# Dilated attention and MoE step on one core: the solo turn takes its token rows from its own table column, and the table's last products move into it

### Which function is being tuned?

```python
def _moe(h, w_router, b_router, w_gate, b_gate, w_up, b_up, w_down, b_down):
    ...
    logits = jnp.einsum('nd,de->ne', xt.astype(jnp.float32), w_router.astype(jnp.float32)) + b_router.astype(jnp.float32)
    top_v, top_i = lax.top_k(logits, TOP_K)
    gates = jax.nn.softmax(top_v, axis=-1)
    ...
    def expert_block(args):
        xblk, e = args
        g = xblk @ w_gate[e] + b_gate[e]
        u = xblk @ w_up[e] + b_up[e]
        g = jnp.minimum(g, SWIGLU_LIMIT)
        u = jnp.clip(u, -SWIGLU_LIMIT, SWIGLU_LIMIT)
        act = (u + 1) * g * jax.nn.sigmoid(SWIGLU_ALPHA * g)
        return act @ w_down[e] + b_down[e]
    ...
    y = jax.ops.segment_sum(yb.astype(jnp.float32) * row_g[:, None], row_tok, num_segments=N + 1)[:N]
```

### What does the change do?

A one-column copy of the table is made for turn 0 alone: as soon as `posm`, `sel` and `G` are there, three DVE operations write column 1 of `place` and `gate_of` from the column of expert 0, and the one-hot columns and the bias selector of turn 0 follow from them (`own[:, 0:1]` comes from the identity matrix ahead of the table). The gather of turn 0 then stands on TensorE ahead of the product that makes the expert numbers. The nine products that make all places move into turn 0, between its gate and up matrices, into one PSUM bank, and DVE takes them from there after its first clip of the turn. ScalarE's two copies of turn 0 move ahead of its wait for the expert numbers; the product `order` gets another PSUM place. The code between the first moved wait and these places on TensorE only changes its position.

```diff
         sums = view(o, 2); o += 2
+        at_first = view(o, 3, 1); o += 3
         back = view(o, NB); o += NB
...
-        PLACE_BANK = (5, 1, 4)
+        PLACE_BANK = 2
...
-            te.wait_ge(selected, 1)
...
-            step(mm(ps[0:NEXP, 3, 0:TURNS], c_free[0:TURNS, :].to_broadcast([TURNS, NEXP]), order[0:TURNS, :], True, True), order_made)
-
-            te.wait_ge(gs_ready, 1)
-            for t, (t0, tn) in enumerate(TOK_TILES):
-                last = tr(ps[0:NEXP, 4, t0:t0 + tn], gs[0:tn, t, :], ident[0:tn, 0:tn])
-            step(last, gsT_made)
-
-            te.wait_ge(own_ready, 2)
-            mm(ps[0:1, 0, 0:TURNS], c_part[0:NEXP, :], own2[0:NEXP, 0:TURNS], True, True)
-            step(mm(ps[0:1, 0, 64:64 + TURNS], ones[0:NEXP, 0:1], starts[0:NEXP, :], True, True), blk_made)
-
-            te.wait_ge(gates_T, 1)
-            te.wait_ge(gsT_ready, 1)
-            for t, (t0, tn) in enumerate(TOK_TILES):
-                mm(ps[0:tn, PLACE_BANK[t], 0:NB], gsT[0:NEXP, t0:t0 + tn], own2[0:NEXP, :], True, False)
-                mm(ps[0:tn, PLACE_BANK[t], 0:NB], ones[0:NEXP, 0:tn], back[0:NEXP, :], False, True)
-                last = mm(ps[0:tn, PLACE_BANK[t], 256:256 + NB], GT[0:NEXP, t0:t0 + tn], own2[0:NEXP, :], True, True)
-                step(last, places_T)
...
+            te.wait_ge(selected, 1)
...
+            te.wait_ge(free_ready, 1)
+            step(mm(ps[0:NEXP, 7, 128:128 + TURNS], c_free[0:TURNS, :].to_broadcast([TURNS, NEXP]), order[0:TURNS, :], True, True), order_made)
+
+            te.wait_ge(gs_ready, 1)
+            for t, (t0, tn) in enumerate(TOK_TILES):
+                last = tr(ps[0:NEXP, 4, t0:t0 + tn], gs[0:tn, t, :], ident[0:tn, 0:tn])
+            step(last, gsT_made)
+
             for i in units(0):
                 gather(0, i)
+
+            te.wait_ge(own_ready, 2)
+            mm(ps[0:1, 0, 0:TURNS], c_part[0:NEXP, :], own2[0:NEXP, 0:TURNS], True, True)
+            step(mm(ps[0:1, 0, 64:64 + TURNS], ones[0:NEXP, 0:1], starts[0:NEXP, :], True, True), blk_made)
+
             for i in units(0):
                 gather_T(0, i)
+
+            def places():
+
+                te.wait_ge(gsT_ready, 1)
+                for t, (t0, tn) in enumerate(TOK_TILES):
+                    c = 2 * NB * t
+                    mm(ps[0:tn, PLACE_BANK, c:c + NB], gsT[0:NEXP, t0:t0 + tn], own2[0:NEXP, :], True, False)
+                    mm(ps[0:tn, PLACE_BANK, c:c + NB], ones[0:NEXP, 0:tn], back[0:NEXP, :], False, True)
+                    last = mm(ps[0:tn, PLACE_BANK, c + NB:c + 2 * NB], GT[0:NEXP, t0:t0 + tn], own2[0:NEXP, :], True, True)
+                    step(last, places_T)
 
             def turn(b, last=False):
 
...
                 take_wait()
                 if isinstance(b, int) and b < SOLO:
                     te.wait_ge(first_in, 16 * EXP_PIECES)
+                    te.wait_ge(gates_T, 1)
                 biases(b)
                 for u, pieces in enumerate((GATE, UP)):
                     for j, i in stage_order(b, pieces):
                         piece(b, j, i, xe, 2 * u)
                     if isinstance(b, int) and b == 0:
+                        if u == 0:
+                            places()
                         bias_sums(u)
                     else:
                         combine(b - 1, u)
...
+            go(TT(own[:, 0:1], ident[:, 2 * NEXP + RESIDENT:2 * NEXP + RESIDENT + 1], ident[:, 3 * NEXP + RESIDENT:3 * NEXP + RESIDENT + 1], ALU.add))
...
+            def one_hot(b):
...
+            def spread(b):
+
+                at = own[:, b:b + 1] if isinstance(b, int) else own[:, ds(b, 1)]
+                ve.tensor_copy(own_b, at.to_broadcast([P, ROWS])).then_inc(own_spread, 1)
+
...
             go(ve.tensor_scalar(c_free[0:TURNS, :], ps[0:TURNS, 6, 0:1], -1.0, c_open[0:TURNS, :], ALU.mult, ALU.add), free_ready)
+
+            r = RESIDENT
+            go(ve.scalar_tensor_tensor(at_first, posm[:, :, r:r + 1], 1.0, sel[:, :, r:r + 1], ALU.add, ALU.mult))
+            go(ve.tensor_scalar(place[:, :, 1:2], at_first, -1.0, None, ALU.add))
+            go(ve.tensor_copy(gate_of[:, :, 1:2], G[:, :, r:r + 1]))
+            one_hot(0)
+            spread(0)
+
             go(ve.scalar_tensor_tensor(own2[0:NEXP, TURNS:NB], iota[0:NEXP, 0:TURNS], c_end[0:NEXP, :], own1[0:NEXP, :],
                                        ALU.is_lt, ALU.mult))
             go(ve.tensor_scalar(c_rows[0:NEXP, :], c_first[0:NEXP, :], float(ROWS), None, ALU.mult))
             go(ve.tensor_scalar(back[0:NEXP, TURNS:NB], own2[0:NEXP, TURNS:NB], c_rows[0:NEXP, :], None, ALU.mult))
             ve.wait_ge(order_made, 1)
-            go(ve.tensor_scalar(again[0:NEXP, :], ps[0:NEXP, 3, 0:TURNS], c_again[0:NEXP, :], None, ALU.is_equal))
-            go(ve.scalar_tensor_tensor(own2[0:NEXP, 0:TURNS], ps[0:NEXP, 3, 0:TURNS], c_light[0:NEXP, :], starts[0:NEXP, :],
+            go(ve.tensor_scalar(again[0:NEXP, :], ps[0:NEXP, 7, 128:128 + TURNS], c_again[0:NEXP, :], None, ALU.is_equal))
+            go(ve.scalar_tensor_tensor(own2[0:NEXP, 0:TURNS], ps[0:NEXP, 7, 128:128 + TURNS], c_light[0:NEXP, :], starts[0:NEXP, :],
                                        ALU.is_equal, ALU.add))
             go(TT(own2[0:NEXP, 0:TURNS], own2[0:NEXP, 0:TURNS], again[0:NEXP, :], ALU.add), own_ready)
             go(ve.tensor_scalar(back[0:NEXP, 0:TURNS], again[0:NEXP, :], c_back[0:NEXP, :], None, ALU.mult), own_ready)
...
             for i in range(PAIR):
                 for u in range(2):
                     go(ve.tensor_copy(own[(2 * i + u) * NEXP:(2 * i + u + 1) * NEXP, :], own2[0:NEXP, TURNS * i:TURNS * (i + 1)]))
-            for t, (t0, tn) in enumerate(TOK_TILES):
-                ve.wait_ge(places_T, t + 1)
-                go(TT(place[0:tn, t, :].rearrange("p (t o) -> p o t", o=PAIR), ps[0:tn, PLACE_BANK[t], 0:NB].rearrange(
-                    "p (o t) -> p o t", o=PAIR), less[0:tn, :].rearrange("p (o t) -> p o t", o=PAIR), ALU.subtract))
-                go(ve.tensor_copy(gate_of[0:tn, t, :].rearrange("p (t o) -> p o t", o=PAIR),
-                                  ps[0:tn, PLACE_BANK[t], 256:256 + NB].rearrange("p (o t) -> p o t", o=PAIR)))
...
+            def take_places():
+
+                for t, (t0, tn) in enumerate(TOK_TILES):
+                    c = 2 * NB * t
+                    ve.wait_ge(places_T, 3)
+                    go(TT(place[0:tn, t, :].rearrange("p (t o) -> p o t", o=PAIR), ps[0:tn, PLACE_BANK, c:c + NB].rearrange(
+                        "p (o t) -> p o t", o=PAIR), less[0:tn, :].rearrange("p (o t) -> p o t", o=PAIR), ALU.subtract))
+                    go(ve.tensor_copy(gate_of[0:tn, t, :].rearrange("p (t o) -> p o t", o=PAIR),
+                                      ps[0:tn, PLACE_BANK, c + NB:c + 2 * NB].rearrange("p (o t) -> p o t", o=PAIR)))
 
             def gated_rows(b):
 
...
             def turn(b, last=False):
 
                 first = isinstance(b, int) and b == 0
-                if not last:
+                if not last and not first:
                     ve.wait_ge(x_made, before(b) + len(units(b)))
                     one_hot(b + 1)
                 for i in units(b):
                     ve.wait_ge(piece_used[i], HALVES * (b if i else stream(b)) + 8)
                     ve.tensor_scalar(tg[i], ps[:, i, 0:256], LIMIT, None, ALU.min).then_inc(g_clipped, 1)
+                if first:
+                    take_places()
+                    ve.wait_ge(x_made, before(b) + len(units(b)))
+                    one_hot(b + 1)
                 for i in units(b):
                     ve.wait_ge(g_sig, done(b, i))
                     TT(sg[i], sg[i], tg[i], ALU.mult).then_inc(glu, 1)
...
                 if not last:
                     spread(b + 1)
 
-            spread(0)
-            one_hot(0)
...
             se.wait_ge(gsT_made, 1)
             copy(gsT[0:NEXP, :], ps[0:NEXP, 4, 0:NT], gsT_ready)
 
+            def copy_rows(b, i):
+                se.wait_ge(x_made, done(b, i))
+                if (not isinstance(b, int) or b > 0) and i in units(b - 1):
+                    se.wait_ge(hotg_ready, done(b - 1, i))
+                se.copy(xrows[i], ps[:, 2 + i, 0:GW]).then_inc(x_copied_rows, 1)
+
+            def copy_x(b, i):
+                se.wait_ge(xT_made, done(b, i))
+                se.copy(xe[i], ps[:, 2 + i, 0:256]).then_inc(xe_ready, 1)
+
+            for i in units(0):
+                copy_rows(0, i)
+            for i in units(0):
+                copy_x(0, i)
+
             def where_to(n):
 
                 t = pair_turn(n)
...
-            for i in units(0):
-                copy_rows(0, i)
-            for i in units(0):
-                copy_x(0, i)
             se.wait_ge(blk_ready, 2)
             for b in range(SOLO + 1):
                 turn(b)
```

More of the change, by code:

```diff
@@ L878, in _ @@
                     step(last, h2_T)
-            te.wait_ge(selected, 1)
-            for t, (t0, tn) in enumerate(TOK_TILES):
```

(46 more changed lines are left out.)

### What does the profiler show before the change?

How to read it: one execution, slowest core, us unless ns; L and a number is a source line. 1 busy time by engine, 2 the same in 40 slices (tenths; PEclk the granted TensorE clock), 3 DMA queues, 4 the chain that set the end, 5 groups by cost and what they waited for, 6 DMA issues and landing times.

```text
span 1438.8 us, 53457 instructions
## 1 busy us (share of the span) xinstructions
PE 1332.1 (93%) x20637; PEld 807.4 (56%) x20637; DVE 477.0 (33%) x1304; ACT 636.8 (44%) x1039; POOL 424.0 (29%) x420
## 2 busy tenths in 40 slices
PE   6998989988889999999999999999999999999995
PEld 3886466756545555555555555555555555555553
DVE  2321634543542323223232232322323223332233
ACT  2112443431215555555555554545555455554553
POOL 0001000001012444444444444444444444444441
PEclk9999899997979999999999999999999999999998
DMA  8975739985247999999999999999999999999993
GB/s 336 354 271 217 261 123 330 358 322 204 117 176 321 421 421 422 422 422 421 422 422 422 421 421 422 422 421 422 421 422 421 422 421 422 422 422 421 422 421 138
DMA packets 97547, 521.30 MB, mean 362 GB/s; under 512 B 9485, under 2 KB 26501, under 8 KB 42206
## 3 DMA queue, kind: packets, MB, share of 16 engines
q1 hardware_dynamic: 96206, 516.16, 88.8%
q0 software_dynamic: 1296, 4.49, 0.9%
HBM read 517.65 MB, written 2.97 MB: 362 GB/s over the span
## 4 chain that ended last, share of the span: by engine, by line
PE 45%; DMA 44%; DVE 3%; ACT 3%; issue 2%; SPq 2%; ACTq 0%; DVEq 0%; POOL 0%
PE ps L574 38%; DMA mem<-in_w_up 25%; DMA mem<-in_w_gate 16%; DMA mem<-in_cache_k 3%; ACT mem L1692 2%; PE ps L941 2%; PE ps L748 2%; PE ps L983 2%; SPq L421 1%; PE ps L589 0%; PE ps L723 0%; DMA mem<-in_x_sample 0%; DVE mem L1074 0%; DVE xT L1451 0%; DVE mem L1090 0%
## 5 line engine op out<-in xcount | busy, mean ns | idle before, releaser
L574 PE MATMUL ps<-mem,hT 128*32 128x256 f32 (+3 forms) x14800 | 882.6, 378 | 38.8 <-DMA mem<-in_w_up 33.1
L574 PEld LDWEIGHTS ps<-mem,hT 128*32 128x32 f32 (+2 forms) x14800 | 511.7, 117 | 396.2 <-DMA mem<-in_w_up 70.5
L540 POOL COPY mem<-mem 128x1024 f32 x396 | 413.0, 1043 | 665.6 <-PE ps L574 300.8
L1692 ACT COPY mem<-mem 128x1024 f32 x396 | 408.6, 1049 | 263.3 <-DMA mem<-in_w_down 110.8
L574 PE MATMUL ps<-mem 128*32 128x259 f32 (+9 forms) x4376 | 214.1, 353 | 15.8 <-ACT mem L1613 3.2
L1466 DVE TENSOR_SCALAR hT<-ps 128x256 f32<-128x256 f32 x67 | 28.5, 425 | 499.1 <-PE ps L574 499.1
L574 PEld LDWEIGHTS ps<-mem 128*32 128x32 f32 (+5 forms) x4376 | 119.3, 111 | 96.7 <-issue 52.6
L1451 DVE SCALAR_TENSOR_TENSOR xT<-ps,mods,xT 128x256 f32<-128x256 f32 x280 | 115.2, 470 | 0.0
L1511 ACT COPY mem<-ps 32x64 f32<-32x64 f32 (+7 forms) x94 | 32.1, 351 | 127.7 <-PE ps L574 100.8
L1737 ACT COPY hT<-ps 128x256 f32<-128x256 f32 x67 | 25.0, 372 | 127.8 <-PE ps L574 127.8
L574 PE MATMUL ps<-hT,mem 128*128 128x288 f32 (+1 forms) x240 | 63.1, 427 | 10.0 <-DVE hT L1327 5.6
(11 more groups left out here) (205 smaller groups left out, 704.5 us busy)
## 6 DMA issues: line engine op xcount, KB each, us to landing
mem<-in_w_up SPq DMA_DIRECT2D x136, 1024.0 KB, 10.9
mem<-in_w_down SPq DMA_DIRECT2D x136, 1024.0 KB, 13.1
mem<-in_w_gate SPq DMA_DIRECT2D x136, 1024.0 KB, 9.5
mem<-in_w_ada SPq DMA_DIRECT2D x24, 1024.0 KB, 8.7
mem<-in_cache_k SPq DMA_DIRECT2D x56, 384.0 KB, 6.8
mem<-in_cache_v SPq DMA_DIRECT2D x56, 384.0 KB, 5.0
mem<-in_w_in SPq DMA_DIRECT2D x12, 1024.0 KB, 12.1
mem<-in_w_out SPq DMA_DIRECT2D x4, 1024.0 KB, 8.5
```

The source lines that it names most:

```text
L540: pool.tensor_copy(mem[:, slot:slot + HALF], mem[:, ds(heavy * (stage_at[HOME[2 * j + 0]] - slot) + slot, HALF)]).then_inc(held_in[0], 1)
L574: return te.matmul(out, a, b, start=first, stop=last)
L1692: se.copy(mem[:, slot:slot + HALF], mem[:, ds(heavy * (stage_at[HOME[2 * j + 1]] - slot) + slot, HALF)]).then_inc(held_in[1], 1)
```

### How long did it take before?

| | before |
|---|---|
| median of 3 runs | 1440.26 us (1438.18 to 1443.58) |
| profiled execution, its own time | 1440.64 us |
| its span in the trace | 1438.8 us |
| busy share PE / PEld / DVE / ACT / POOL | 93% / 56% / 33% / 44% / 29% |
| DMA, mean over the span | 362 GB/s |
| chain that ended last | PE 45%, DMA 44%, DVE 3%, ACT 3%, issue 2%, SPq 2% |

### What was predicted before the run?

The prediction took the kernel as bound by the weight stream, which resumes with turn 1. An earlier solo turn minus the places inside it, 5.6 - 2.0 = 3.6 us, takes 1440.3 to 1436.7 us, between 1433.2 and 1440.6.

### What happened to the run time?

New time over old: 0.9969, so close to no change.

The changed kernel took 1436.91 us (median of 20 runs, 1431.81 to 1443.62) against 1441.71 us for the kernel before (20 runs, 1437.64 to 1447.55). The ratio is 0.9969, with a 95% interval of 0.9956 to 0.9982: 2.6 to 6.3 us less, 4.5 us in the middle. The profiled execution took 1438.79 us, its span is 1436.9 us.

The account below looks back on a forecast made before the run.

Parts of the forecast that it names:

- What sets the end: Start of turn 1 sets when the weight stream resumes; every microsecond won there should reach the end whole.
- The start of the turn: Solo turn on TensorE: start put at about 408.3 us instead of 413.90 us, 5.6 us earlier.
- The five DVE operations: Ahead of the solo turn's gather: 0.2 to 0.35 us each, about 1.2 us with gaps; gather starts near 403.7 us.
- The product for the expert numbers: On TensorE behind the gather: takes 0.5 us ahead of the transposes that lead to the solo turn.
- The places inside the turn: Places moved into the solo turn: 3.5 us of TensorE at the low clock before, about 2.0 us there.
- The later expert numbers: Expert numbers and first six transfers come some 2.4 us later, at no cost: over 10 us slack before turn 1.
- The way to the other side: Solo turn and stream: clock rises no earlier, places stretch the turn, expert numbers' 2.4 us carry through; about 1442 us.

### Why was the prediction right?

Times in this part count from the start of the DVE operation that makes the value which opens the table columns (`free_ready`), called the opening value. The resume is the start of the first `in_w_down` transfer after it, with which the weight stream is back at its full rate.

The main cause of the gain: the solo turn (turn 0, on the expert whose weights are already there) begins 5.65 us earlier, 6.08 us instead of 11.73 us after the opening value, because its rows are gathered before the expert numbers and the places of all turns are made. The weight stream, which is idle with full staging buffers until turn 1 uses them, therefore resumes 5.43 us earlier (32.08 us instead of 37.51 us), and the end follows the resume at a constant distance, 999.0 to 999.7 us in nine traces. The measured ratio of 0.9969 (0.9956 to 0.9982) is 4.5 us.

The forecast was a gain of 3.6 us, to 1436.7 us, and 1436.91 us were measured. That the two times lie within 0.2 us is luck: the forecast counted from 1440.3 us, the median of three runs, and 20 runs of the kernel before gave 1441.71 us. What can be judged is the gain, and its sum had one term missing.

**What sets the end.** The forecast said that every microsecond at the start of turn 1 reaches the end whole. It does, within what the runs resolve: with 40 products of 128 rows added to the solo turn the stream resumed 21.5 us later, and the kernel took 1456.73 us against 1436.91 us for the change alone.

**The start of the turn.** Forecast 5.6 us earlier, traces 5.65 us. The five DVE operations that make the turn's own columns were put at 1.2 us; the gather began 1.35 us after the start of the opening value, 1.1 us after its end, instead of 7.16 us. From the gather to the turn it took 4.73 us instead of 4.57 us. The product for the expert numbers behind the gather was named with 0.5 us ahead of the transposes, but the 5.6 us do not hold it (with it they would be 5.1 us). Leaving it out was right, though no reason was given: in the trace it ended at 409.79 us while ScalarE copied the gathered rows until 409.92 us, so it is hidden. With the places put back ahead of the turn, and the gather left early, the turn began at 9.38 us: 2.35 us of the 5.65 us are the earlier gather, 3.30 us the places out of the way.

**The places inside the turn.** Forecast to cost 2.0 us there. From the end of the gate matrix to the start of the up matrix TensorE took 4.08 us (415.56 to 419.64 us), against 2.13 us for the bias products alone before: 1.95 us. Ahead of the turn they cost 3.30 us, so the move is worth 1.35 us.

**The later expert numbers.** Forecast 2.4 us later at no cost. They came 2.1 us later, and with twelve DVE copies ahead of them, which put them off by 4.7 us more, the stream resumed only 0.36 us later.

**What the sum left out: the clock in the gate matrix.** The forecast priced the clock for the places and took the gate matrix at 4.95 us as it stood. That row of the kernel before was partly at the low clock (granted 0.50 until 417.6 us in its trace, 1.00 after, that is 1.2 and 2.4 GHz). In both traces of the changed kernel the clock was full from 5.2 or 5.3 us after the opening value, ahead of the turn, and the gate matrix took 3.66 us and the small products ahead of it 0.67 us instead of 1.11 us: 1.73 us more. With it the sum closes: 5.65 - 1.95 + 1.73 = 5.43 us, or, by cause, 2.35 us for the earlier gather, 1.35 us for the places and 1.73 us for the clock.

The term is not there in every execution. In the two kernels with 40 products added behind the gate matrix, in the same order up to there, the clock rose only 10.2 us after the opening value and the matrix took 5.16 and 5.17 us. In the one with products of 128 rows, the 19.59 us from their start to that of the places taken off, the resume stands at 34.02 us, 3.49 us earlier than before: that is the gain without this term, close to the forecast, and it shows that the gain is not the clock's alone. How often the term is there the times do not tell: their interval of 2.6 to 6.3 us holds 3.5 us as well as 5.4 us.

The mean granted clock of an execution does not tell it either. It was 0.979 or more in 11 of 21 executions of the changed kernel (their median 1435.6 us; of the other ten 1440.4 us) and in 2 of the 34 of the kernel before for which it was recorded, and in both kernels the time falls by about 1.0 us for each 0.001 of it. But the two traces of the changed kernel, with means of 0.975 and 0.981 and times of 1438.79 and 1434.21 us, had the same solo turn (resume at 32.08 and 32.05 us). What sets them apart lies ahead of the opening value, which came at 405.30 and 400.35 us.

**The way to the other side.** The forecast named a clock that rises no earlier together with expert numbers that carry through, for 1442 us. The second half does not happen. The first half was seen in one trace: with the places ahead of the turn again the clock rose at 15.5 us, where it had risen before (15.4 us), the gate matrix took 6.16 us, and the stream resumed at 36.37 us; but there the places did not stretch the turn. With the gather behind the expert numbers the clock rose 12.0 us after the opening value, fell again in the up matrix (5.35 us instead of 3.66 us), and the kernel took 1442.90 us, a ratio of 1.0005 (0.9992 to 1.0019) to the kernel before. There the turn still began 3.6 us earlier than before; the places inside it (1.95 us) and the clock took all of it back.

What stays open: why the clock rises near 5 us after the opening value in three traces of the changed order and near 10 us in two. In the three it had fallen 4.9 to 5.1 us ahead of the opening value, in the two 3.4 and 3.5 us ahead; whether the one follows from the other no run shows. It was not tried to keep the clock up through the table stage.

### What carries over to other kernels?

Where a stream waits with full buffers for the first consumer, look for the one value that this consumer needs and make it ahead of the table that serves everyone; put the rest where the engine already runs at the full clock. Compare two traces from a common event next to the change, not from the start of the span: here the part ahead of the change moved by 5 us between two executions of one kernel, as much as the whole gain. And price every row of the moved stretch at both clock levels, also those rows that the change doesn't touch.

### What did the runs show of the hardware?

Forty additional products of 32 contraction rows kept TensorE busy for 100% of a stretch of 32 us in which the granted clock stayed at 0.50 (1.2 GHz), 0.47 us for each instruction of 288 columns; the same number of products with 128 rows ran at 1.00 (2.4 GHz), 0.246 us each. The difference was 20 us in the resume of the weight stream (73.61 against 53.61 us after the opening value). Besides their rows the two kinds differed in their operands and in the transfers beside them (a DMA share of 0.13 and 0.53 in the stretches looked at).

With the places ahead of the turn, TensorE was busy without a gap for 7 us (402.50 to 409.50 us), first with the gather of 128 rows and then mainly with the 32-row products of the places, and the granted clock stayed at 0.50 until 416.5 us. In the changed kernel, where the transposes follow the gather with gaps, it rose at 410.6 us. With the gather behind the expert numbers the clock fell from 1.00 to 0.50 at 422.4 us, 0.65 us behind a stretch of 4.1 us with only 32-row products, and rose again at 425.8 us; in the changed kernel the same stretch was followed by an up matrix wholly at 1.00. These are single traces, and the rise came at different times also in kernels that do the same up to it.
